# Every norm joint regrouped: last residual and its squares in two token halves, the joint's weight split cut around the root

## What was changed

- The last residual of a sublayer is added in two halves of 256 tokens. After each half, ScalarE (before: VectorE) squares it, and TensorE sums it; the keep_warm matmul between the two groups of sums is gone.
- The weight split that came last at a joint (high part on ScalarE during the last residual, low part on VectorE between squares and variance) is cut into two halves of 512 columns. ScalarE makes the first before the root and the second after it; VectorE makes the first between the root's refinement and the scaling, and the second after the last h_lo.
- At the head of the GLA stage log_gate(1), gate_sums(1) and masks_of_gla change places with their neighbours.
- Names are merged (variance, finish_rstd and inverse into root).

```diff
...
@@ -680,21 +684,25 @@
                 nc.scalar.activation(ybuf[0:m, s, :], psP[0:m, s, :], func, **kw).then_inc(evac_done, 1)
                 pos.step()
-            def project(gate_col=None):
+            def project(N, l, gate_col=None):
                 for m in range(KT):
                     if m == KT - 2:
                         nc.scalar.activation(warm[:, :], ident[:, 0:1], ACT.Sqrt)
                     if m < KT - 2:
                         hi(3, D)
-                    residual(m == KT - 1, m, gate_col)
-                    if m >= KT - 2:
+                    residual(m == KT - 1, m, N, l, gate_col)
+                    if m == KT - 2:
                         hi(2, D)
-            def residual(last, m, gate_col):
+            def residual(last, m, N, l, gate_col):
                 if last:
                     pos.step()
+                    act.wait_ge(N.tail_ready, N.turns(l) + 1)
+                    nc.scalar.activation(sq[:, 0:T // 2], xT[:, m, 0:T // 2], ACT.Square).then_inc(N.half_ready, 1)
+                    act.wait_ge(evac_done, pos.count(RING))
+                    nc.scalar.activation(sq[:, T // 2:T], xT[:, m, T // 2:T], ACT.Square).then_inc(N.acc_ready, 1)
                 elif gate_col is None:
                     evac()
                 else:
@@ -704,11 +712,20 @@
                 act.wait_ge(N.var_ready, N.turns(l) + 1)
                 nc.scalar.activation(small[:, N.set, 1, :], small[:, N.set, 0, :], ACT.Sqrt).then_inc(N.std_ready, 1)
-            def norm(N, l, dst, sh=None, only_std=False, only_hi=False):
-                if not only_hi:
-                    std(N, l)
-                if only_std:
-                    return
+            def hi_half(half):
+
+                if half == 0:
+                    act.wait_ge(landed[pos.slot(2)], pos.landed(2))
+                    act.wait_ge(tile_done, pos.free(2))
+                s, cols = pos.slot(2), slice(half * D // 2, (half + 1) * D // 2)
+                i = nc.scalar.activation(w_hi[:, s, cols], raw[:, s, cols], copy)
+                if half:
+                    i.then_inc(hi_done, 1)
+
+            def norm(N, l, dst, sh=None):
+                hi_half(0)
+                std(N, l)
+                hi_half(1)
                 for m in range(N.kt):
                     act.wait_ge(N.t_ready, N.turns(l) * N.kt + (m + 1))
                     if sh is None:
@@ -722,7 +739,7 @@
                 act.wait_ge(angle_ready, 1)
                 nc.scalar.activation(rope2[:, :], ang[:, :], ACT.Sin).then_inc(sin_ready, 1)
-            def ffn(l, nxt, gate_col=None, after_second=None):
+            def ffn(l, N, next_l, nxt, gate_col=None, after_second=None):
                 for n, (f0, nf) in enumerate(PARTS):
                     if n == 2 and after_second:
                         after_second()
@@ -740,8 +757,9 @@
                         nc.scalar.activation(warm[:, :], ident[:, 0:1], ACT.Sqrt)
                     for m in range(KT):
-                        residual(n + 1 == len(PARTS) and m == KT - 1, m, gate_col)
-                        if shapes[rest + m + 3]:
+                        ends = n + 1 == len(PARTS) and m == KT - 1
+                        residual(ends, m, N, next_l, gate_col)
+                        if shapes[rest + m + 3] and not ends:
                             hi(2, shapes[rest + m + 3])
@@ -889,9 +907,9 @@
                 copied(2 * g)
                 copied(2 * g + 1)
             mixed(7)
-            project()
+            project(N_ffn0, 0)
             norm(N_ffn0, 0, h_split[0])
-            ffn(0, (D, D, D))
+            ffn(0, N_gla, 0, (D, D, D))
             norm(N_gla, 0, h_split[0])
             def log_gate(c):
@@ -937,7 +955,6 @@
                     log_gate(0)
                 elif i == 3:
                     exps(0)
-                    log_gate(1)
                 elif i == 4:
                     exps(1)
                 elif at == 1 and 1 <= g < 4:
@@ -957,16 +974,18 @@
                     evac(scale=float(P) ** -0.5 if kind == "q" else 1.0)
                 if i < 24:
                     hi(2, D)
-                if 1 <= g < 4 and at in (0, 2):
+                if i == 3:
+                    log_gate(1)
+                elif 1 <= g < 4 and at in (0, 2):
                     log_gate(2 * g + at // 2)
             hi(2, D)
-            project()
+            project(N_ffn1, 0)
             norm(N_ffn1, 0, h_split[0])
-            ffn(0, (D, D, D), after_second=rotation)
+            ffn(0, N_f1, 0, (D, D, D), after_second=rotation)
             for l in range(2):
                 act.wait_ge(lpar_ready, l + 1)
                 norm(N_f1, l, h_split[0], lambda m: shift[:, l, 0, m:m + 1])
-                ffn(l, (D, D, D), lambda m: gate[:, l, 0, m:m + 1])
+                ffn(l, N_mix, l, (D, D, D), lambda m: gate[:, l, 0, m:m + 1])
                 norm(N_mix, l, h_split[0], lambda m: shift[:, l, 1, m:m + 1])
                 lands = [pos.uses[(pos.p + a) % RING] + 1 for a in range(3)]
                 first = pos.n
@@ -1086,9 +1105,9 @@
                     conv_hi(m)
                 for a, s in enumerate(lands):
                     pos.uses[(pos.p + a - len(MIXER)) % RING] = s - 1
-                project(lambda m: gate[:, l, 1, m:m + 1])
+                project(N_f2, l, lambda m: gate[:, l, 1, m:m + 1])
                 norm(N_f2, l, h_split[0], lambda m: shift[:, l, 2, m:m + 1])
-                ffn(l, (D, D, D) if l == 0 else (0, 0, 0), lambda m: gate[:, l, 2, m:m + 1])
+                ffn(l, N_f1, l + 1, (D, D, D) if l == 0 else (0, 0, 0), lambda m: gate[:, l, 2, m:m + 1])
             std(*LAST)
@@ -1156,9 +1175,9 @@
                 pos.step()
                 pos.step()
-            def token_sums(src, dst):
-
-                for b in range(4):
+            def token_sums(src, dst, blocks=range(4)):
+
+                for b in blocks:
                     mm = nc.tensor.matmul(dst[:, b:b + 1], src[:, b * P:(b + 1) * P], ones[:, 0:1],
                                           start=True, stop=True)
                 return mm
@@ -1188,9 +1207,10 @@
                 pe.wait_ge(N.head_ready, N.turns(l) + 1)
                 token_sums(acc, psM).then_inc(N.head_stat, 1)
-                keep_warm(1)
+                pe.wait_ge(N.half_ready, N.turns(l) + 1)
+                token_sums(sq, psS[:, 1, T:2 * T], (0, 1))
                 pe.wait_ge(N.acc_ready, N.turns(l) + 1)
-                token_sums(sq, psS[:, 1, T:2 * T]).then_inc(N.stat_ready, 1)
+                token_sums(sq, psS[:, 1, T:2 * T], (2, 3)).then_inc(N.stat_ready, 1)
                 if part is not None:
                     ada_sum(part)
                 keep_warm(2)
@@ -1720,6 +1740,14 @@
                 v.tensor_tensor(w_lo[:, s, 0:cols], raw[:, s, 0:cols], w_hi[:, s, 0:cols].bitcast(F32), ALU.subtract)\
                     .then_inc(lo_done, 1)
+            def lo_half(half):
+
+                dve.wait_ge(hi_done, pos.count(3))
+                s, cols = pos.slot(2), slice(half * D // 2, (half + 1) * D // 2)
+                i = v.tensor_tensor(w_lo[:, s, cols], raw[:, s, cols], w_hi[:, s, cols].bitcast(F32), ALU.subtract)
+                if half:
+                    i.then_inc(lo_done, 1)
+
             def y(m=P):
                 dve.wait_ge(evac_done, pos.count(RING + 1))
@@ -1740,8 +1768,6 @@
                 if m == 0:
                     ins = v.tensor_tensor(into[:, :], src, src, ALU.mult)
-                elif m == KT - 1:
-                    ins = v.tensor_tensor(sq[:, :], src, src, ALU.mult)
                 else:
                     chain.link(v.tensor_tensor(sq[:, :], src, src, ALU.mult))
                     ins = v.tensor_tensor(into[:, :], into[:, :], sq[:, :], ALU.add)
@@ -1752,12 +1778,6 @@
                 else:
                     chain.link(ins)
-            def inverse(k, last):
-
-                var, dev, inv, aux = k
-                chain.link(v.reciprocal(inv, dev))
-                newton(var, inv, aux, last)
-
             def newton(var, inv, aux, last):
                 chain.link(v.scalar_tensor_tensor(aux, inv, -0.5, inv, ALU.mult, ALU.mult))
@@ -1767,26 +1787,23 @@
             def smalls(i):
                 return [small[:, i, k, :] for k in range(4)]
-            def rstd(N, l, width, stat=None, head=False):
-                variance(N, l, width, stat, head)
-                finish_rstd(N, l)
-
-            def variance(N, l, width, stat, head):
+            def variance(N, l, width, stat):
                 var, dev, inv, aux = smalls(N.set)
-                if head:
-                    dve.wait_ge(N.head_stat, N.turns(l) + 1)
-                    chain.link(v.tensor_scalar(aux, psM[:, 0:4], 1.0 / width, EPS, ALU.mult, ALU.add))
-                    dve.wait_ge(N.stat_ready, N.turns(l) + 1)
-                    i = v.scalar_tensor_tensor(var, psS[:, 1, T:T + 4], 1.0 / width, aux, ALU.mult, ALU.add)
-                else:
```

(64 more changed lines are left out.)

## The program it belongs to

```python
def rms_norm(x, gain):
    xf = x.astype(jnp.float32)
    y = xf * lax.rsqrt(jnp.mean(xf * xf, axis=-1, keepdims=True) + RMS_EPS)
    return (y * gain.astype(jnp.float32)).astype(x.dtype)

def modulate(h, shift, scale):
    return h * (1 + scale[:, None, :]) + shift[:, None, :]

# second block; the first has the same without modulate and gates
for l in range(DEPTH):
    mod = jnp.split(c_act @ w_ada[l] + b_ada[l], N_MOD, axis=-1)
    h = modulate(rms_norm_2(x, ffn1_norm[l]), mod[0], mod[1])
    x = x + FFN_RESIDUAL * (1 + mod[2])[:, None, :] * swiglu_2(h, ffn1_w_gu[l], ffn1_w_down[l])
    h = modulate(rms_norm_2(x, mix_norm[l]), mod[3], mod[4])
    y = hybrid_mixer(h, cos, sin, ...)
    x = x + (1 + mod[5])[:, None, :] * y
    h = modulate(rms_norm_2(x, ffn2_norm[l]), mod[6], mod[7])
    x = x + FFN_RESIDUAL * (1 + mod[8])[:, None, :] * swiglu_2(h, ffn2_w_gu[l], ffn2_w_down[l])
return rms_norm_2(x, final_norm)
```

## The kernel as it stood

| | before |
|---|---|
| median of 3 runs | 3547.13 us (3547.12 to 3547.46) |
| profiled execution | 3548.39 us, span 3546.6 us |
| TensorE (PE) busy | 3509.2 us, 99% |
| VectorE (DVE) busy | 2071.5 us, 58% |
| ScalarE (ACT) busy | 1300.6 us, 37% |
| granted TensorE clock | 0.996 |
| w_lo of 1024 columns, L1720 | mean 1199 ns |
| w_hi of 1024 columns, L674 | mean 1034 ns |
| chain that ended last | PE 93%, DVE 4%, issue 2%, ACT 1% |

### Profiler output for the unedited kernel

One profiled execution on the slowest core, in us unless ns is written; L12 is line 12 of the kernel. 1 busy time (PEld: TensorE's weight loads), 2 busy tenths in 40 slices (PEclk: granted clock), 3 DMA queues, 4 the chain that ended last, 5 costly groups with the idle time before them and its releaser, 6 DMA issues.

```text
span 3546.6 us, 45935 instructions
## 1 busy us (share of the span) xinstructions
PE 3509.2 (99%) x17180; PEld 2842.1 (80%) x17180; DVE 2071.5 (58%) x3438; ACT 1300.6 (37%) x2116; POOL 63.8 (2%) x122
## 2 busy tenths in 40 slices
PE   9999999999999999999999999999999999999999
PEld 7777777888876788888888777888888887778887
DVE  5777776666866567685334757433543347673334
ACT  5555554322343332233323444323332334443222
POOL 0000000000000000000000000000000000000000
PEclk9999999999999999999999999999999999999999
DMA  4222222656511265652333222323323332223232
GB/s 145 82 68 78 75 69 102 217 197 212 165 60 54 92 210 193 205 189 93 97 95 95 79 67 75 97 98 96 96 88 99 97 93 79 67 70 103 94 102 78
DMA packets 142102, 387.35 MB, mean 109 GB/s; under 512 B 21680, under 2 KB 63024, under 8 KB 141936
## 3 DMA queue, kind: packets, MB, share of 16 engines
q1 hardware_dynamic: 127024, 306.65, 27.0%
q0 software_dynamic: 14912, 78.52, 6.5%
HBM read 382.11 MB, written 2.10 MB: 108 GB/s over the span
## 4 chain that ended last, share of the span: by engine, by line
PE 93%; DVE 4%; issue 2%; ACT 1%; DMA 0%; SPq 0%; DVEq 0%; ACTq 0%
PE psP L1108 25%; PE psP L1113 25%; PE psP L1109 25%; PE psP L1258 3%; PE psP L1265 3%; PE psP L1259 3%; PE psS L1321 1%; PE psM L1627 1%; PE psS L1604 1%; PE psS L1487 1%; PE psS L1290 1%; PE psS L1303 0%; PE psS L1471 0%; PE psS L1309 0%; PE psS L1615 0%
## 5 line engine op out<-in xcount | busy, mean ns | idle before, releaser
L1108 PE MATMUL psP<-h_hi,w_hi 128*128 128x512 f32 x2664 | 1053.4, 395 | 5.3 <-ACT h_hi L717 2.2
L1109 PE MATMUL psP<-h_hi,w_lo 128*128 128x512 f32 x2664 | 1039.1, 390 | 0.0
L1113 PE MATMUL psP<-h_lo,w_hi 128*128 128x512 f32 x2664 | 1029.3, 391 | 0.0
L1720 DVE TENSOR_TENSOR w_lo<-raw,w_hi 128x1024 fp32r<-128x1024 f32 (+1 forms) x465 | 557.7, 1199 | 402.2 <-ACT w_hi L674 395.6
L680 ACT ACTIVATE ybuf<-psP 128x512 f32<-128x512 f32 (+1 forms) x401 | 239.4, 597 | 1205.3 <-PE psP L1113 1203.5
L1108 PEld LDWEIGHTS psP<-h_hi,w_hi 128*128 128x128 f32 x2664 | 501.0, 188 | 127.4 <-issue 26.1
L1113 PEld LDWEIGHTS psP<-h_lo,w_hi 128*128 128x128 f32 x2664 | 498.7, 188 | 108.6 <-DVE h_lo L1801 5.0
L1109 PEld LDWEIGHTS psP<-h_hi,w_lo 128*128 128x128 f32 x2664 | 501.3, 188 | 99.5
L674 ACT ACTIVATE w_hi<-raw 128x1024 fp32r<-128x1024 f32 (+1 forms) x465 | 480.7, 1034 | 97.2 <-PE psP L1113 97.2
L1108 PE MATMUL psP<-a_hi,w_hi 128*128 128x512 f32 x1248 | 486.5, 390 | 1.2 <-ACT a_hi L1061 1.2
L1109 PE MATMUL psP<-a_hi,w_lo 128*128 128x512 f32 x1248 | 485.9, 389 | 0.0
(11 more groups left out here) (333 smaller groups left out, 3534.4 us busy)
## 6 DMA issues: line engine op xcount, KB each, us to landing
raw<-in_gu SPq DMA_DIRECT2D x264, 512.0 KB, 3.3
adaw<-in_ada POOLq DMA_DIRECT2D x96, 768.0 KB, 5.8
raw<-in_down SPq DMA_DIRECT2D x96, 448.0 KB, 3.3
raw<-in_down SPq DMA_DIRECT2D x48, 512.0 KB, 3.6
raw<-in_qkv SPq DMA_DIRECT2D x40, 512.0 KB, 3.7
raw<-in_mix_in SPq DMA_DIRECT2D x34, 512.0 KB, 3.2
raw<-in_qkv SPq DMA_DIRECT2D x64, 256.0 KB, 3.0
raw<-in_wo SPq DMA_DIRECT2D x32, 512.0 KB, 3.3
```

What stands on the lines that cost most here:

```text
L1108: nc.tensor.matmul(psP[:, s, :], hi, rhs[0](kt), start=(n == 0), stop=False)
L1109: nc.tensor.matmul(psP[:, s, :], lo, rhs[0](kt), start=False, stop=False)
L1113: mm = nc.tensor.matmul(psP[:, s, :], w_hi[:, s, kt * P:kt * P + P], rhs[1](kt), start=False, stop=(n == K - 1))
L1720: v.tensor_tensor(w_lo[:, s, 0:cols], raw[:, s, 0:cols], w_hi[:, s, 0:cols].bitcast(F32), ALU.subtract)\
```

## On the chip

About level: a run takes 0.31% less time than it did.

| | before | after |
|---|---|---|
| median | 3547.12 us | 3534.57 us (3533.59 to 3539.70) |
| ratio, 95% interval | | 0.9969, 0.9960 to 0.9978 |
| profiled execution | 3548.39 us | 3535.66 us |
| its span | 3546.6 us | 3533.6 us |

The account below looks back on a forecast made before the run. TensorE is busy for 99% of the span, so only time in which it does nothing useful can be saved. 5.7 us less 0.8, about 5 us saved from 3547.13, gives 3542.2 us, range 3539.6 to 3545.0.

Parts of the forecast that it names:

- The regrouping at the head of the GLA stage is off the path: Head of the GLA stage: the new order of gate log, gate sums and masks was taken to save nothing.
- Ten joints at 0.57 us each: Chain from last residual to variance at ten norm joints: about 0.57 us saved at each, 5.7 us in all.
- 0.09 us saved ahead of the sums: Joint, residual to second sums: two half adds and one half square take about 1.37 us instead of 1.46.
- 0.48 us in the sums: Joint, sums to variance: first half's sums run meanwhile, leaving half of 0.97 us of sum loads behind the second square.
- The first half of the split fits before the scaling: Joint, between root and spread: 0.69 us of split fits into VectorE's 0.74 us idle, with nothing to spare.
- 0.8 us of stall for the second half in six joints: After the last h_lo, six joints with a shift: slower VectorE stalls TensorE 0.1 to 0.2 us each, about 0.8 together.
- The way to the other side: Third tile at nine joints: second split half too late, about 1.2 us each, 10.8 lost, 3552 us; chance of slower 0.02.

## Review

### Why the prediction was wrong

The measured gain is 12.5 us (3547.12 to 3534.57); about 5 were forecast. The main cause of the difference, and the larger half of the gain, is the order of work on ScalarE at the head of the GLA stage, which gives 6.3 us in the trace and, put alone into the kernel before, 6.6 us (3546.58 to 3540.01). The forecast had put it at nothing. With the joints alone changed the kernel took 3540.5 us, within the range given for the whole.

- **"The regrouping at the head of the GLA stage is off the path": this step failed.** ScalarE had the log of the second gate queued ahead of the eviction of the fourth tile. That log waits for a chain on VectorE (the masks, then the gate's bias), so it began only at 994.97 us and the eviction (the copy of the tile out of PSUM) at 996.83, though the tile's last product had been issued at 993.28. TensorE needed the evicted tile for its transposes and stood still for 3.79 us; it then ran at half clock for 5.4 us, which cost 2.5 more. With the log behind the eviction the tile leaves as soon as it is done. With only the log and its sums moved the kernel took 3540.9 us and the wait was gone; with only the masks moved the wait was still 2.4 us and the gain 2.2 us; with the wait kept and filled with warming matmuls the clock stayed full and that stretch was 2.5 us shorter. The trace of the kernel before had said so: TensorE's longest single wait of the whole program is the very one (who waited for what: us in all, times, longest),

```profile
PE psS L1434 <- ACT ybuf L680: 3.8, 1, 3.8
```

  and the diff takes away the instruction that stood in front of what TensorE waits for there. The prediction gives no row of that stage and no reason for calling it off the path.
- **The clock's price.** The prediction counted waits at face value. Of the 6.3 us here 2.5 came after the wait: granted clock 1.00 ahead of it, 0.50 behind it, and matmuls of 512 columns starting every 0.43 us, not 0.23. The Trainium skill, "TensorE: Matmul & The Clock Gate", section "What's actually happening", says that a clock gate sets TensorE's rate by how busy it has recently been, with 1.2 and 2.4 GHz as the two states; the traces agree, with 0.50 behind the idle 3.79 us and 1.00 when the same 3.8 us were filled with matmuls.
- **Ten joints at 0.57 us each: right in size, by another path.** Residual to variance went from 2.65 to 2.08 us in the first joint, 5.6 us less over all ten; the joints alone made the kernel 6.1 us faster (3546.58 to 3540.52). But the sum was made of 0.09 us saved ahead of the sums, with both half adds and the second square in the path, and 0.48 us in the sums, half of which were to run beside the second square. The trace has it the other way round: the sums start 0.92 us after the residual, not 1.46, as soon as the first half is squared, and save 0.54 us; from their start to the variance it is 1.16 us, not 1.19, since TensorE has all eight weight loads (0.97 us) still ahead of it and the second square ends before it is needed. That 0.54 and 0.03 add up to the same 0.57 as 0.09 and 0.48 is luck.
- **The first half of the split fits before the scaling: right.** From variance to scaling it is 1.95 us before and after, in every joint where the clock stayed full. And the cut is needed: with halves of residual and squares kept but the split whole and at its old place, the kernel took 3558.5 us, 23.9 us more than the changed one. Both its parts then lie in the chain to the variance, which comes 1.5 us later at each of nine joints (13.7 us in all), and the clock was at one half in all nine.
- **0.8 us of stall for the second half in six joints: wrong, nothing was lost.** The third tile's first product starts 0.23 to 0.24 us after the last of the second, in every joint; in the first joint the half split was done 0.5 us before TensorE began that tile.
- **The way to the other side,** that this second half comes too late for the third tile and costs 1.2 us at each of nine joints (3552 us), did not come about for the same reason.

### What to carry to other kernels

Where a diff reorders instructions of an engine's queue, look up what the moved one waits for and what stands behind it, and whether TensorE's wait view has a long entry there, before its worth is set to zero: an engine that is 37% busy held up one that is 99% busy. Put an eviction that TensorE waits for ahead of work that waits for other engines. Price an idle TensorE as the wait plus the slow products behind it, and where the wait can't be removed, fill it. And check a forecast term by term: a right total can hide two wrong terms.

### What the hardware showed beyond that

- A wait of 3.79 us cost 6.3 us; one of 2.41 us still cost about 4.1 us (6.3 less the 2.2 gained when it was shortened), so about 1.7 us in slow products. The same 3.8 us filled with fourteen matmul instructions cost 3.8 us and no more. The price behind a wait is not fixed: in the kernel with the joints alone changed, the same 3.79 us had 0.9 us less of it, about 1.6 us.
- The clock can fall in a joint that is filled in part: three of nine joints before and four after had warming matmuls at half clock (the slower of a joint's two groups of four instructions took 1.95 to 2.40 us, not 1.24 to 1.32), and which ones differed from trace to trace. That scatter, of 0.4 to 1.4 us a joint, is of the size of what was changed at a joint, so a joint's gain is read from its chain, not from its whole length.
